# Last weight requests of an expert loop in order of use, with the second-last pair's down projection moved into its own turn

## Chip, core and metric

The kernel runs on one NeuronCore of a Trainium2 chip. The core has a matrix engine (TensorE, PE in the profile), a vector engine (VectorE, DVE), a scalar engine (ScalarE, ACT), GpSimd (POOL) and SyncE (SP), which here only issues transfers. Sixteen DMA engines serve the core's transfers. The engines run on their own and meet at semaphores. The metric is the device time of one execution in microseconds, lower is better.

## What is computed

One inference step of a one-layer hybrid decoder: latent attention and a Mamba-2 branch in parallel, then a mixture of experts. There are 256 prompt tokens and 8 sample tokens of width 1024, all in float32. The change touches only the mixture of experts, which is this, cut short:

```python
N_EXPERTS, TOP_K, D_MODEL, F_EXPERT = 64, 6, 1024, 256

def moe_ffn(h, p):
    t = h.reshape(b * s, d)
    ...                                   # combine: (tokens, experts), six weights per token
    gte = jnp.einsum('td,edf->tef', t, p['w_gate_e'])
    upe = jnp.einsum('td,edf->tef', t, p['w_up_e'])
    routed = jnp.einsum('tef,efd->td', jax.nn.silu(gte) * upe * combine[:, :, None], p['w_down_e'])
    shared = (jax.nn.silu(t @ p['w_gate_s']) * (t @ p['w_up_s'])) @ p['w_down_s']
    return (routed + shared).reshape(b, s, d)
```

Each expert has 2 MB of gate and up weights and 1 MB of down weights, so 64 experts are 192 MB that have to come from HBM in every execution.

## The kernel before

**Stages.** The kernel computes the mixer first, then the router, and from about 458 us on runs the expert loop over 32 pairs of experts (`NPAIR`), expert `e` of pair `q` being `2q` or `2q+1`. The work is done by hand-written programs, one per engine, that are ordered by their text alone. Nothing is scheduled by a planner.

**One pair on TensorE.** `turn_half` (L2298) transposes the pair's gathered rows of tokens; ScalarE copies them to `xt` (L2506). `gate_up(e)` (L2382) is the gate and the up projection of one expert, contracted over eight blocks of 128 (the trace has 32 matmuls for it, two for each of the program). ScalarE takes the Silu (L2515), VectorE multiplies (`hh`, L2606). `turn_inner` (L2392) transposes the product of both experts and VectorE copies it to `ht` (L2614). `down_half(q, h)` (L2322) is the down projection of the pair for columns `h*512` to `h*512+511`, 16 matmuls in the trace, contracted over two blocks of 128 (`k`); VectorE copies the result to `yo`, which the trace calls `sq` (L2562, `half_out`). `combine(n)` (L2333) multiplies it by the routing weights (`wmat`, L2579) and adds it to the tokens' sums in PSUM. GpSimd gathers the rows and weights ahead and scatters the samples' rows (L2237).

**Order on TensorE.** In turn `q` it is: gate and up of both experts of pair `q`; down of pair `q-1` (both halves); transposes of pair `q+1`; `turn_inner(q)`; combine of pair `q-1`. After the last turn come down and combine of pair 31. So down of a pair is always one turn late, and the steps from `gate_up` to `ht` have down of the pair before beside them.

**Weights.** There are six slots for gate/up weights and six for down weights (`SLOTS`, `DSLOTS`), which lie in buffers that are free by then. In the trace they are called `ring`, `slot_b`, `done_out` (two of gate/up, one of down), `slot_f`, `row_of` and `x`. SyncE's program (L2191 to L2213) issues the requests: at step `e` gate/up of expert `e+6` once `gate_up(e)` is done (`load_gu`, L1658), and at odd `e` the two down tiles of experts `e+3` and `e+4` once the slots are free (`load_dn`, L1666). The last four down tiles are issued in column halves by `load_dn_halves` (L1673): pair 30's at step 58, pair 31's at step 59, each half as 2 KB pieces, with a semaphore of its own for each half of a pair. A semaphore of a slot reaches its count when all sixteen DMA engines have written their part.

**Tail.** After the combine of pair 31, ScalarE squares, VectorE scales and adds the residual (L2704 to L2718), and the output is stored.

Of the kernel before, what the change touches and what calls it, by code (L numbers as in the profile page):

```python
# [21 lines left out]
D = 1024  # L22
KD = D // P
# [43 lines left out]
LB = 64  # L67
# [60 lines left out]
def build(nc, io):  # L128
    with ExitStack() as top:
# [1478 lines left out]
        with ExitStack() as moe:  # L1608
# [34 lines left out]
            first_half_in = [sem(f"first_half_in{i}", moe) for i in range(2)]  # L1643
            second_half_in = [sem(f"second_half_in{i}", moe) for i in range(2)]
# [23 lines left out]
            def load_dn_halves(sp, first):  # L1668
                sp.wait_ge(half_done, (first - DSLOTS) // 2 * 2 + 2)
                for h, landed in ((0, first_half_in), (1, second_half_in)):  # L1670
                    for e in (first, first + 1):
                        part = io["w_e"][e][:, GU:EW].rearrange("p (k c) -> p k c", k=2)[:, :, h * 512:(h + 1) * 512]
                        sp.dma_start(dn_w[e % DSLOTS][:, :, h * 512:(h + 1) * 512], part).then_inc(landed[first // 2 % 2], 16)  # L1673
# [434 lines left out]
            with ExitStack() as ph:  # L2108
# [80 lines left out]
                with nc.Block() as block:  # L2189
# [3 lines left out]
                    def _(sp):  # L2193
# [94 lines left out]
                    def _(pe):  # L2288
# [15 lines left out]
                        def down_half(q, h):  # L2304

                            pe.wait_ge(ht_ready, q + 1)
                            if q >= NPAIR - 2:
                                pe.wait_ge((first_half_in, second_half_in)[h][q % 2], 32)
                            for e in (2 * q, 2 * q + 1):
                                if q >= NPAIR - 2:  # L2310
                                    continue
# [12 lines left out]
                            mm.then_inc(half_done, 1)  # L2324

# [45 lines left out]
                        def gate_up(e):  # L2371
# [25 lines left out]
                        for q in range(NPAIR):  # L2397
                            for e in (2 * q, 2 * q + 1):
                                gate_up(e)
                            if q:  # L2400
# [14 lines left out]
                            if q:  # L2415
                                combine(2 * q - 2)
                                combine(2 * q - 1)
                            if q == 3:
# [12 lines left out]
                        for h in range(2):  # L2431
                            down_half(NPAIR - 1, h)
# [122 lines left out]
                    def _(dve):  # L2555
# [45 lines left out]
                        for q in range(NPAIR):  # L2601
# [5 lines left out]
                            if q:  # L2607
# [21 lines left out]
                            if q == NPAIR // 2:  # L2629
                                more = overflow(dve)  # L2630
                        weight_matrix(NPAIR - 1)
# [238 lines left out]
```

## Time and profile before

| | us |
|---|---|
| device time, median of 3 runs | 937.67 (936.11 to 937.75) |
| device time of the profiled execution | 937.63 |
| span of the profiled execution, first to last instruction | 935.5 |
| TensorE busy | 877.9 (94%) |
| VectorE, ScalarE, GpSimd busy | 328.7, 198.7, 154.4 |
| moved by DMA | 325.46 MB, mean 348 GB/s |

The time is 2.1 us above the span, for what lies before the first and after the last instruction. Busy time alone does not say what bounds a stretch. For that one reads which wait ends last in it (the chain that ended last), how busy the DMA engines were there, and what each transfer's consumer waited for.

### The profile page before, as it was taken

What the parts mean: (1) busy time and instruction counts of PE and PEld (TensorE: products, weight loads), DVE (VectorE), ACT (ScalarE), POOL (GpSimd) and SP (SyncE); (2) the same over time, 40 slices, a digit from 0 to 9 for tenths busy, and PEclk for the clock granted to TensorE, in tenths of its full rate; (3) what the DMA queues carried; (4) which work ended last, traced back from release to release, by engine and by line L of the source; (5) the groups of instructions that cost most, each with busy time, mean ns of one, the idle gap of its engine ahead of it and who ended that gap; (6) DMA issues with size and microseconds to landing.
All of it is one profiled execution on the core that took longest, in us unless ns stands there. A gap on an engine that the chain in (4) does not pass through costs nothing.

```text
span 935.5 us, 18107 instructions
## 1 busy us (share of the span) xinstructions
PE 877.9 (94%) x7475; PEld 571.9 (61%) x7475; DVE 328.7 (35%) x794; ACT 198.7 (21%) x507; POOL 154.4 (17%) x185
## 2 busy tenths in 40 slices
PE   5999999998889899999899999999999999989897
PEld 3888888875666668756755555554555554545452
DVE  2315580047334598536323212212122121212214
ACT  2000110316223299024111111111011111111112
POOL 0000000032377000000212122121221221212110
PEclk9999999999999799999999999999999999999999
DMA  9966766727499847999899999999999999999994
GB/s 363 388 231 245 282 258 242 297 94 260 153 335 349 329 161 259 410 415 397 330 417 421 421 420 421 418 417 425 417 423 417 422 419 420 421 422 420 421 401 156
DMA packets 61236, 325.46 MB, mean 348 GB/s; under 512 B 16321, under 2 KB 25394, under 8 KB 40610
## 3 DMA queue, kind: packets, MB, share of 16 engines
q1 hardware_dynamic: 47218, 305.53, 81.2%
q0 software_dynamic: 12176, 18.56, 5.8%
q8 instruction: 61, 1.00, 0.4%
q10 hardware_dynamic: 1760, 0.20, 0.2%
q14 instruction: 21, 0.17, 0.0%
HBM read 326.65 MB, written 15.81 MB: 366 GB/s over the span
## 4 chain that ended last, share of the span: by engine, by line
PE 35%; DMA 12%; SPq 2%; DVE 1%; issue 0%; ACT 0%
PE bank L2382 17%; PE bank L2322 9%; PE bank L2333 4%; DMA slot_b<-in_w_e 4%; DMA x<-in_w_e 4%; DMA row_of<-in_w_e 4%; PE bank L2298 2%; SPq L1658 1%; PE bank L2392 1%; PE bank L2368 1%; SPq L1666 1%; DVE slot_b L2704 0%; DVE slot_b L2712 0%; PE bank L2352 0%; ACT slot_b L2533 0%
## 5 line engine op out<-in xcount | busy, mean ns | idle before, releaser
L420 PE MATMUL bank<-h,ring 128*128 128x264 f32 x608 | 138.4, 388 | 0.5 <-PE bank L420 0.3
L420 PEld LDWEIGHTS bank<-h,ring 128*128 128x128 f32 x608 | 114.6, 190 | 21.9 <-issue 2.8
L2606 DVE TENSOR_TENSOR hh<-sge,bank 64x256 f32<-64x256 f32 x64 | 27.1, 423 | 257.0 <-ACT sge L2515 249.9
L1678 POOL DMA_INDIRECT xg<-tok_rows,tab_g x32 | 32.1, 1002 | 331.3 <-PE bank L2298 321.3
L2515 ACT ACTIVATE sge<-bank 64x256 f32<-64x256 f32 x64 | 24.1, 377 | 270.7 <-PE bank L2382 270.7
L2322 PE MATMUL bank<-ring,ht 128*32 128x512 f32 x320 | 72.5, 595 | 8.4 <-DMA x<-in_w_e 4.5
L2382 PE MATMUL bank<-done_out,xt 128*64 128x256 f32 x704 | 78.4, 381 | 0.8 <-DVE ht L2614 0.8
L2382 PE MATMUL bank<-ring,xt 128*64 128x256 f32 x672 | 77.2, 382 | 0.3 <-ACT xt L2506 0.3
L2562 DVE COPY sq<-bank 128x512 f32<-128x512 f32 x64 | 44.3, 691 | 73.1 <-PE bank L2322 73.1
L2382 PEld LDWEIGHTS bank<-done_out,xt 128*64 128x64 f32 x704 | 50.5, 137 | 30.3 <-issue 7.2
L2382 PEld LDWEIGHTS bank<-ring,xt 128*64 128x64 f32 x672 | 46.8, 137 | 34.9 <-issue 14.1
L2333 PE MATMUL bank<-sq,wmat 64*128 64x512 f32 x256 | 65.6, 609 | 0.0
L2506 ACT COPY xt<-bank 128x512 f32<-128x512 f32 x64 | 34.4, 589 | 133.7 <-PE bank L2298 133.7
L2322 PEld LDWEIGHTS bank<-ring,ht 128*32 128x32 f32 x320 | 18.0, 109 | 51.3 <-issue 51.3
L2298 PEld LDWEIGHTS bank<-con,xg 128*128 128x128 f32 x256 | 27.4, 141 | 28.6 <-issue 28.6
L2322 PE MATMUL bank<-done_out,ht 128*32 128x512 f32 x176 | 39.9, 595 | 4.6 <-DMA row_of<-in_w_e 4.6
L633 POOL DMA_DIRECT2D ring<-in_cache x12 | 7.2, 601 | 211.6 <-issue 201.6
L2382 PE MATMUL bank<-slot_b,xt 128*64 128x256 f32 x352 | 39.9, 379 | 0.4 <-DMA slot_b<-in_w_e 0.4
L2322 PE MATMUL bank<-slot_b,ht 128*32 128x512 f32 x176 | 39.9, 595 | 0.0
L2322 PE MATMUL bank<-row_of,ht 128*32 128x512 f32 x176 | 39.9, 595 | 0.0
L2298 PE MATMUL bank<-con,xg 128*128 128x128 f32 x256 | 34.9, 279 | 2.9 <-PEq L1728 1.8
L2244 POOL DMA_INDIRECT tok_j<-weight_tab,tok_i x32 | 32.2, 1006 | 26.9 <-issue 16.7
(489 smaller groups left out, 1313.1 us busy)
## 6 DMA issues: line engine op xcount, KB each, us to landing
ring<-in_w_units SPq DMA_DIRECT2D x25, 2048.0 KB, 11.5
done_out<-in_w_e SPq DMA_DIRECT2D x22, 2048.0 KB
ring<-in_w_e SPq DMA_DIRECT2D x20, 2048.0 KB
slot_b<-in_w_e SPq DMA_DIRECT2D x11, 2048.0 KB
slot_f<-in_w_e SPq DMA_DIRECT2D x10, 2048.0 KB
ring<-in_w_e SPq DMA_DIRECT2D x19, 1024.0 KB
slot_b<-in_w_e SPq DMA_DIRECT2D x10, 1024.0 KB
done_out<-in_w_e SPq DMA_DIRECT2D x10, 1024.0 KB
```

Of the source, the lines that this page charges most:

```text
L420: mm = pe.matmul(bank[:, t % NB, 0:T], w[:, j, k, :], h[:, k, :], start=(k == 0), stop=(k == KD - 1))
L1658: sp.dma_start(gu_at[e % SLOTS], io["w_e"][e][:, 0:GU]).then_inc(gu_in[e % SLOTS], 16)
L1678: pool.indirect_dma_start(xg[q % AHEAD][:, :], None, tok_rows, bass.IndirectOffsetOnAxis(ap=tab_g[:, q:q + 1].bitcast(U32), axis=0), bound ...
L2244: pool.indirect_dma_start(wv[:, q:q + 1], None, weight_tab, bass.IndirectOffsetOnAxis(ap=tab_w[:, q:q + 1].bitcast(U32), axis=0), bounds_c ...
L2298: mm = pe.transpose(bank[:, 5 + h, i * P:(i + 1) * P], xg[q % AHEAD][:, k * P:(k + 1) * P], ident)
L2322: mm = pe.matmul(bank[lo:lo + HB, 6 + h, :], ht[q % 2][:, e % 2 * 2 + k, l * HB:(l + 1) * HB], down_at(e)[:, k, h * 512:(h + 1) * 512], st ...
L2333: mm = pe.matmul(bank[:, 2 * l + h, :], wmat[q % 2][at, :], yo[q % NYO][at, h * 512:(h + 1) * 512], start=(q == 0), stop=(q == NPAIR - 1))
L2382: mm = pe.matmul(bank[c * LB:(c + 1) * LB, 4 + e % 2, 0:FE], xt[:, k, e % 2 * LB:(e % 2 + 1) * LB], gu_w[e % SLOTS][:, k, c * FE:(c + 1) * ...
L2506: act.copy(xt[:, KD // 2 * h:KD // 2 * (h + 1), :], bank[:, 5 + h, :].rearrange("p (k n) -> p k n", n=P)).then_inc(xt_ready, 1)
L2515: act.activation(sg[e % 2][:, :], bank[0:LB, 4 + e % 2, 0:FE], ACT.Silu).then_inc(sg_ready, 1)
L2562: dve.tensor_copy(yo[q % NYO][:, h * 512:(h + 1) * 512], bank[:, 6 + h, :]).then_inc(y_ready, 1)
L2606: dve.tensor_tensor(hh[e % 2][:, :], sg[e % 2][:, :], bank[LB:2 * LB, 4 + e % 2, 0:FE], ALU.mult).then_inc(hh_ready, 1)
```

## The change

Three things change, all at the end of the expert loop but one.

1. SyncE's order and its waits. For experts 8 to 61 it now waits, ahead of the gate/up request of expert `e+6`, until the gate/up tile of expert `e+4` has landed. The down tiles of pair 30 are requested whole and ahead of the gate/up tiles of experts 62 and 63. Expert 63's gate/up tile comes in two halves, by blocks of the contraction. The down tiles of pair 31 come last, split by `k` (4 KB pieces), first `k = 0` of both experts and then `k = 1`.
2. TensorE runs down of pair 30 in turn 30 itself, behind the combine of pair 29, and the combine of pair 30 between the two `gate_up` of turn 31.
3. Down of pair 31 runs over `k` outside and column halves inside. VectorE's program follows.

```diff
+            def landed_gu(sp, e):
+                sp.wait_ge(gu_in[e % SLOTS], 16 * gu_times(e))
+
+            def load_last_gu(sp, e):
+                sp.wait_ge(gu_done, e - SLOTS + 1)
+                for part, landed in ((slice(0, GU // 2), gu_in[e % SLOTS]), (slice(GU // 2, GU), last_gu_in)):
+                    sp.dma_start(gu_at[e % SLOTS][:, part], io["w_e"][e][:, part]).then_inc(landed, 16)
+
+            def load_last_dn(sp, first):
                 sp.wait_ge(half_done, (first - DSLOTS) // 2 * 2 + 2)
-                for h, landed in ((0, first_half_in), (1, second_half_in)):
+                for k in range(2):
                     for e in (first, first + 1):
-                        part = io["w_e"][e][:, GU:EW].rearrange("p (k c) -> p k c", k=2)[:, :, h * 512:(h + 1) * 512]
-                        sp.dma_start(dn_w[e % DSLOTS][:, :, h * 512:(h + 1) * 512], part).then_inc(landed[first // 2 % 2], 16)
+                        sp.dma_start(dn_w[e % DSLOTS][:, k, :], io["w_e"][e][:, GU + k * D:GU + (k + 1) * D]).then_inc(last_dn_in[k], 16)
...
                         for e in range(NE):
-                            if e + SLOTS < NE:
+                            if e + SLOTS < NE - 2:
+                                if e > 1:
+                                    landed_gu(sp, e + SLOTS - 2)
                                 load_gu(sp, e + SLOTS)
...
-                            if e == NE - 6:
-                                load_dn_halves(sp, NE - 4)
-                            if e == NE - 5:
-                                load_dn_halves(sp, NE - 2)
+                            if e == NE - 7:
+                                landed_gu(sp, NE - 4)
+                                for n in (NE - 4, NE - 3):
+                                    load_dn(sp, n)
+                                landed_gu(sp, NE - 3)
+                                load_gu(sp, NE - 2)
+                                sp.wait_ge(dn_in[(NE - 3) % DSLOTS], 16 * dn_times(NE - 3))
+                                load_last_gu(sp, NE - 1)
+                                landed_gu(sp, NE - 2)
+                                load_last_dn(sp, NE - 2)
...
+                        def down_last():
+                            q = NPAIR - 1
+                            pe.wait_ge(ht_ready, NPAIR)
+                            pe.wait_ge(y_ready, NE - 2)
+                            for k in range(2):
+                                pe.wait_ge(last_dn_in[k], 32)
+                                for h in range(2):
+                                    for e in (2 * q, 2 * q + 1):
...
+                                    if k == 1:
+                                        mm.then_inc(half_done, 1)
...
+                                if e == NE - 1 and k == KD // 2:
+                                    pe.wait_ge(last_gu_in, 16)
...
                         for q in range(NPAIR):
-                            for e in (2 * q, 2 * q + 1):
-                                gate_up(e)
-                            if q:
+                            gate_up(2 * q)
+                            if q == NPAIR - 1:
+                                combine(NE - 4)
+                                combine(NE - 3)
+                            gate_up(2 * q + 1)
+                            if 0 < q < NPAIR - 1:
                                 down_half(q - 1, 0)
...
-                            if q:
+                            if 0 < q < NPAIR - 1:
                                 combine(2 * q - 2)
                                 combine(2 * q - 1)
+                            if q == NPAIR - 2:
+                                for h in range(2):
+                                    down_half(q, h)
...
-                        for h in range(2):
-                            down_half(NPAIR - 1, h)
+                        down_last()
```

TensorE's program from the combine of pair 29 to the combine of pair 31, before (`ht0` and `wmat0` belong to even pairs, `ht1` and `wmat1` to odd ones; L2382 is `gate_up`, L2322 down, L2392 `turn_inner`, L2333 combine; the down rows come four times over for each pair):

```order
L2333 MATMUL bank<-sq,wmat1 128x512 x4
L2382 MATMUL bank<-done_out_4780,xt 64x256 x32
L2322 MATMUL bank<-ring,ht0 32x512 x2
L2322 MATMUL bank<-slot_b,ht0 32x512 x2
...
L2392 MATMUL bank<-con,hh0 128x64 x2
L2392 MATMUL bank<-con,hh1 128x64 x2
L2333 MATMUL bank<-sq,wmat0 128x512 x4
L2322 MATMUL bank<-done_out_4780,ht1 32x512 x2
L2322 MATMUL bank<-row_of_49,ht1 32x512 x2
...
L2333 MATMUL bank<-sq,wmat1 128x512 x4
```

The same stretch in the changed program, where L2412 is `gate_up`, L2335 and L2349 down, L2422 `turn_inner` and L2361 combine:

```order
L2361 MATMUL bank<-sq,wmat1 128x512 x4
L2335 MATMUL bank<-ring,ht0 32x512 x2
L2335 MATMUL bank<-slot_b,ht0 32x512 x2
...
L2412 MATMUL bank<-done_out_4780,xt 64x256 x16
L2361 MATMUL bank<-sq,wmat0 128x512 x4
L2412 MATMUL bank<-done_out_4780,xt 64x256 x16
L2422 MATMUL bank<-con,hh0 128x64 x2
L2422 MATMUL bank<-con,hh1 128x64 x2
L2349 MATMUL bank<-done_out_4780,ht1 32x512 x2
L2349 MATMUL bank<-row_of_49,ht1 32x512 x2
...
L2361 MATMUL bank<-sq,wmat1 128x512 x4
```

Down of pair 30 moved from behind both `gate_up` of turn 31 to ahead of them, the combine of pair 30 moved between them, and `turn_inner` of pair 31 now follows the last `gate_up` directly.

SyncE's last requests, from the gate/up tiles of experts 62 and 63 (before):

```order
L1658 DMA done_out_4780<-in_w_e 128x4096 x2
L1673 DMA ring<-in_w_e 128x2x512
L1673 DMA slot_b<-in_w_e 128x2x512
...
L1673 DMA done_out_4780<-in_w_e 128x2x512
L1673 DMA row_of_49<-in_w_e 128x2x512
```

and from the down tiles of pair 30 in the changed program:

```order
L1666 DMA ring<-in_w_e 128x2048
L1666 DMA slot_b<-in_w_e 128x2048
L1658 DMA done_out_4780<-in_w_e 128x4096
L1674 DMA done_out_4780<-in_w_e 128x2048 x2
L1680 DMA done_out_4780<-in_w_e 128x1024
L1680 DMA row_of_49<-in_w_e 128x1024
...
```

The bytes are the same. Pair 30's down tiles (`ring`, `slot_b`) moved ahead of the gate/up tiles of experts 62 and 63, and the pieces of the last pair's down tiles are rows of 1024 elements in place of two of 512.

## Rows read from the trace of the kernel before

**Rows 1.** The page: DMA busy tenths and rate in 40 slices of the span.

```profile
DMA  9966766727499847999899999999999999999994
GB/s 363 388 231 245 282 258 242 297 94 260 153 335 349 329 161 259 410 415 397 330 417 421 421 420 421 418 417 425 417 423 417 422 419 420 421 422 420 421 401 156
```

**Rows 2.** The chain that ended last (start us, us, what), from 738 us on.

```profile
738.64 38.73 DMA slot_b<-in_w_e
...
863.16 38.29 DMA x<-in_w_e
901.70 3.64 PE bank L2322 x32
905.34 1.02 PE bank L2298 x8
906.69 1.83 PE bank L2333 x8
908.52 7.06 PE bank L2382 x64
915.58 3.57 PE bank L2322 x32
919.15 0.33 PE bank L2392 x3
919.48 1.83 PE bank L2333 x8
921.32 3.57 PE bank L2322 x32
924.89 1.08 PE bank L2333 x4
```

**Rows 3.** Timeline of TensorE: `gate_up(61)` and down 29, with their waits in brackets.

```profile
896.56 3.67 PE L2382 MATMUL bank<-slot_b,xt 128*64 128x256 f32 x32 [0.35 <-DMA slot_b<-in_w_e]
...
901.70 0.62 PE L2322 MATMUL bank<-ring,ht 128*32 128x512 f32 x2 [1.46 <-DMA x<-in_w_e]
```

**Rows 4.** Windows: length, busy of PE, PEld, DVE, ACT, POOL; clock, DMA share, GB/s.

```profile
905.00:910.00 5.00, 5.00 (x38) 2.98 (x36) 1.30 (x2) 1.07 (x2) 0.92 (x1) 1.00 0.88 339
910.00:914.00 4.00, 4.00 (x40) 2.68 (x38) 0.42 (x1) 0.38 (x1) 0.00 (x0) 1.00 1.03 381
916.00:918.00 2.00, 2.00 (x24) 0.64 (x20) 1.18 (x3) 1.49 (x3) 0.00 (x0) 1.00 0.71 266
918.00:920.00 2.00, 2.00 (x20) 0.71 (x14) 0.97 (x3) 0.00 (x0) 0.00 (x0) 1.00 0.33 122
920.00:922.40 2.40, 2.40 (x19) 0.83 (x20) 0.78 (x3) 0.00 (x0) 0.91 (x1) 1.00 0.14 41
```

**Rows 5.** The request of the very last piece (SyncE, `row_of`), and its landing.

```profile
L1673 SPq DMA_DIRECT2D row_of<-in_w_e x1: 1217/1217/1217, 911.0 to 911.0; - x1
...
DMA to landing us min/median/max: 11.3/11.3/11.3
```

**Rows 6.** First pair, timeline: from `gate_up` to `ht` with no down beside it.

```profile
462.97 3.65 PE L2382 MATMUL bank<-slot_b,xt 128*64 128x256 f32 x32
467.64 1.06 PE L2298 MATMUL bank<-con,xg 128*128 128x128 f32 x8 [1.01 <-DVE hh L2606]
468.63 0.46 PE L2392 MATMUL bank<-con,hh 64*128 64x64 f32 x4
469.13 0.61 DVE L2614 COPY ht<-bank 128x256 f32<-128x256 f32 x1 [1.64 <-PE bank L2392]
469.89 2.38 PE L2382 MATMUL bank<-done_out,xt 128*64 128x256 f32 x20 [0.80 <-DVE ht L2614]
```

**Rows 7.** Page, DMA issues: KB each, median us from issue to landing.

```profile
x_rows<-in_x_rows SPq DMA_DIRECT2D x1, 1024.0 KB, 7.3
w_uv<-in_w_uv SPq DMA_DIRECT2D x1, 512.0 KB, 9.2
w_sd<-choice_rows SPq DMA_DIRECT2D x1, 192.0 KB, 2.9
```

More of the change, by code:

```diff
@@ L1642, in build @@
             half_done, gu_done = sem("half_done", moe), sem("gu_done", moe)
-            first_half_in = [sem(f"first_half_in{i}", moe) for i in range(2)]
-            second_half_in = [sem(f"second_half_in{i}", moe) for i in range(2)]
+            last_gu_in, last_dn_in = sem("last_gu_in", moe), [sem(f"last_dn_in{k}", moe) for k in range(2)]
+            spare_in = sem("spare_in", moe)
             x_in = [sem(f"xg_in{i}", moe) for i in range(AHEAD)]
@@ L1666, in load_dn @@
                 sp.dma_start(dn_at[e % DSLOTS], io["w_e"][e][:, GU:EW]).then_inc(dn_in[e % DSLOTS], 16)
-            def load_dn_halves(sp, first):
+            def landed_gu(sp, e):
[5 more added lines that the diff above has]
+            def load_last_dn(sp, first):
                 sp.wait_ge(half_done, (first - DSLOTS) // 2 * 2 + 2)
-                for h, landed in ((0, first_half_in), (1, second_half_in)):
+                for k in range(2):
                     for e in (first, first + 1):
-                        part = io["w_e"][e][:, GU:EW].rearrange("p (k c) -> p k c", k=2)[:, :, h * 512:(h + 1) * 512]
-                        sp.dma_start(dn_w[e % DSLOTS][:, :, h * 512:(h + 1) * 512], part).then_inc(landed[first // 2 % 2], 16)
+                        sp.dma_start(dn_w[e % DSLOTS][:, k, :], io["w_e"][e][:, GU + k * D:GU + (k + 1) * D]).then_inc(last_dn_in[k], 16)
             def gather(pool, q):
@@ L2306, in down_half @@
                             pe.wait_ge(ht_ready, q + 1)
-                            if q >= NPAIR - 2:
-                                pe.wait_ge((first_half_in, second_half_in)[h][q % 2], 32)
+                            if q == NPAIR - 2:
+                                pe.wait_ge(xt_ready, NE)
                             for e in (2 * q, 2 * q + 1):
-                                if q >= NPAIR - 2:
-                                    continue
                                 if e == EXTRA:
@@ L2324, in down_half @@
                             mm.then_inc(half_done, 1)
+                        def down_last():
[6 more added lines that the diff above has]
+                                    for e in (2 * q, 2 * q + 1):
+                                        for l in range(2):
+                                            lo = l * LB + e % 2 * HB
+                                            mm = pe.matmul(bank[lo:lo + HB, 6 + h, :], ht[q % 2][:, e % 2 * 2 + k, l * HB:(l + 1) * HB],
+                                                           dn_w[e % DSLOTS][:, k, h * 512:(h + 1) * 512], start=(k == 0), stop=(k == 1))
+                                    if k == 1:
+                                        mm.then_inc(half_done, 1)
                         def combine(n):
@@ L2414, in _ @@
                             turn_inner(q)
-                            if q:
+                            if 0 < q < NPAIR - 1:
                                 combine(2 * q - 2)
                                 combine(2 * q - 1)
+                            if q == NPAIR - 2:
+                                for h in range(2):
+                                    down_half(q, h)
                             if q == 3:
@@ L2606, in _ @@
                                 dve.tensor_tensor(hh[e % 2][:, :], sg[e % 2][:, :], bank[LB:2 * LB, 4 + e % 2, 0:FE], ALU.mult).then_inc(hh_ready, 1)
-                            if q:
+                            if 0 < q < NPAIR - 1:
                                 weight_matrix(q - 1)
@@ L2630, in _ @@
                                 more = overflow(dve)
+                            if q == NPAIR - 2:
+                                weight_matrix(q)
+                                half_out(2 * q)
+                                half_out(2 * q + 1)
                         weight_matrix(NPAIR - 1)
```

## The prediction, made before the changed kernel was run

> **What bounds the kernel now.** I read the end of the span first, with the chain that ended last, then the DMA engines' share beside it, and then single waits.
>
> The page's slices show DMA at nine tenths or more from about 468 us to 912 us, near 420 GB/s [rows 1]. Up to 738 us the chain is TensorE's own work. From there it runs through down tiles that were requested some 38 us before they were used [rows 2]: the weights have become the slower side. The last such link is the second tile of pair 29, asked for at 863.16 us and landed 38.29 us later, at 901.45. TensorE had waited 1.46 us for it [rows 2, 3].
>
> After 901.70 us the chain has no transfer in it any more. It is TensorE without a break: down 29, transposes, `turn_inner`, combine 29, both `gate_up` of turn 31, down 30, `turn_inner`, combine 30, down 31, until 924.89 [rows 2]. That is 23.19 us of work behind one landing. Behind it stand the last combine and a tail of vector work that the change leaves alone.
>
> The transfers run beside that chain. After the tile of pair 29 the queue still holds 8 MB (2 + 2 for the gate/up tiles of 62 and 63, 4 for the down tiles of pairs 30 and 31). The last piece lands at 911.0 + 11.3 = 922.3 us [rows 5], so 8 MB took 922.3 - 901.45 = 20.85 us, 2.6 us per MB. TensorE began down 31 at 921.32, one column half before that last landing. So both sides end within a microsecond or two of each other, and TensorE's is the one that counts.
>
> **1. Requests in order of use.** It moves no bytes, and the clock of the queue is the slowest of the sixteen DMA engines, since a tile is there only when all have written. At 2.6 us per MB after 901.45 the changed order gives: down 30 landed at 906.7, gate/up 62 at 911.9, the two halves of 63 at 914.5 and 917.1, down 31 with `k = 0` at 919.7 and `k = 1` at 922.3. The 2 KB pieces go away: they ran at 381 GB/s [rows 4] against 421 before [rows 1], which is 11.0 against 10.0 us for 4.19 million bytes. No row shows weights in 4 KB pieces in this place. If those run like the large ones, the last landing comes 1.0 us earlier, at 921.3; if like the 2 KB ones, half of that saving stays. I take 922.3 to 921.3, and it will not matter, by the sum below.
>
> **2. The waits for `landed_gu`.** They hold SyncE back, and behind them stand the later gate/up and down requests. When expert `e+4` has landed, the queue still holds gate/up `e+5` and two down tiles, 4 MB or 10.4 us of the slowest engine's work. At the three last gates it holds 4 MB, then 4 MB, then for expert 63 only gate/up 62, 2 MB or 5.2 us, and for the last down tiles the 2 MB of expert 63. A gate costs nothing while the time from a request to its first bytes is below what is queued. The shortest row is 2.9 us from issue to landing for 192 KB; a 1 MB transfer of 7.3 us less its own 2.6 gives 4.7 [rows 7]. Both are under 5.2, so I put the cost at 0. The far end is under the rivals.
>
> The Trainium skill speaks against such gates (DMA: Bandwidth & Descriptors, Rules for kernel authors): issue a DMA early and wait for it late, so that its fixed cost overlaps. [...]
>
> **3. Down 30 in turn 30.** The 3.57 us move from behind the two `gate_up` to ahead of them. TensorE is free for it at about 908.5 and its tiles are there at 906.7. `gate_up(62)` then starts at 908.5 + 3.6 = 912.1, with its tile landed at 911.9: no wait, but only 0.2 us to spare. It ends at 915.6, combine 30 (1.83) at 917.5, and `gate_up(63)` can run to 921.0; its second half landed at 917.1 and is wanted at 919.2. So the work itself costs nothing and gains nothing: TensorE was never idle after 901.70.
>
> **4. What the move uncovers.** This is the term that decides. Before, ScalarE's Silu and VectorE's product for experts 62 and 63 ran beside down 30, and the copy to `ht` beside combine 30; only `turn_inner`'s 0.33 us stood in the chain [rows 2]. In the changed order `gate_up(63)` is followed by `turn_inner(31)` and that by down 31, with nothing between. The first pair of the loop shows what this costs, because it too has no down beside it. TensorE idles 1.01 us for `hh`, then has 0.46 us of `turn_inner`, then idles 0.80 us until `ht` is copied [rows 6]. I leave out the 1.06 us of transposes of that pair, for turn 31 has none; without them the copy would start at once after `turn_inner`. Sum 1.01 + 0.46 + 0.80 = 2.27 us, less the 0.33 that was there already: **+1.94 us**. From below, the 0.80 could be partly the copy alone, 0.61 us, so +1.75; from above add 0.3 us for the two switches between `gate_up` and combine, +2.2. I take 1.94, which is the nearest row for the very same steps.
>
> **5. Down 31 by `k`.** It lets `k = 0` start before `k = 1` has landed. Down 31 would start at 921.0 + 2.27 = 923.3, and by then both parts have landed (922.3 at the latest). The `k` split buys nothing; 32 matmuls take 3.57 us as before, to 926.8. Finishing the first column half late costs nothing either: it is complete half of a `k` pass, 0.9 us, before the end, and VectorE's copy fits in that, so combine 31 starts as early after down as before.
>
> **Sum.** Against the profiled execution (span 935.5, time 937.63, which is 0.04 below the median of the runs): 0 + 0 + 0 + 1.94 + 0 gives a span of 937.4 and a time of 939.6. The end of down 31 moves from 924.89 to 926.8. The transfers alone would have allowed 922.3 + 1.8 (the `k = 1` half) = 924.1. The change prepares for a DMA-bound end, and by these rows the end is bound by TensorE's chain.
>
> **The rivals.**
>
> **Slow engines catch up (not slower).** What counts is the slowest DMA engine. The share falls to 0.88, 0.71, 0.33 and 0.14 before the last landing [rows 4], so on average an engine had 0.6 + 0.6 + 1.3 + 2.1 = 4.6 us less to do or was held off. If the engines share one limit, holding back the fast ones, as `landed_gu` does, gives their bandwidth to the slow one, and every late tile lands up to 4.6 us earlier, pair 29's too. TensorE's chain then starts up to 4.6 us earlier. The end is 939.6 - 4.6 = 935.0 at best; it beats the old kernel from 1.94 us on. For it: the waits since 738 us all went to the slowest engine. Against it: while some engines had already finished, the others were no faster. The rate per share was 339/0.88 = 385 and 266/0.71 = 375 GB/s, the 381/1.03 = 370 of full activity hardly differs, and the small pieces explain the level [rows 4]. The Trainium skill (HBM Reference, Specifications) says that a core streaming alone is bounded by its 16 DMA engines at about 425 GB/s; the 420 and 421 of [rows 1] agree, and by that there is nothing to inherit. Chance 0.13, most of it at 935.0 to 937.5.
>
> **The chain starts a little earlier by chance (about no change).** The landing of pair 29 is the slowest of sixteen engines and may shift by a microsecond with code that runs otherwise; the runs before lie 1.6 us apart. With 0.5 to 2 us earlier the time is 937.6 to 939.1. Chance 0.22.
>
> **The gates starve the queue (slower).** If a new request needs more than the 5.2 us that are queued, gate/up 63 and the last down tiles come late. The far row is 9.2 us to landing for 512 KB [rows 7], 7.9 without its own 1.3. Then each of the last two gates opens a gap of 2.7 us, `k = 1` lands at 927.7, down ends at 929.6, 2.8 later than in my sum: 942.4. It decides once a gap makes `k = 1` land after 925.0. Chance 0.10.
>
> **How the numbers follow.** My own case, 939.6 with its own range 938.6 to 941.0, has 0.55; of that 0.40 lies above the bound of slower and 0.15 below. A measurement of this kernel can tell about 0.2%, 1.9 us, from no change, so the bound stands at 939.5, almost at my number. Faster (below 935.8): 0.08, 0.07 of the first rival and 0.01 of the second. Same: 0.42 (0.06 of the first rival, 0.21 of the second, 0.15 of my case). Slower: 0.50 (0.40 of my case, 0.10 of the third rival). The range for 8 in 10 runs from 936.4, inside the first rival, to 941.8, short of the third's end.
>
> **What would show it.** Right: TensorE idle by about 1.0 us ahead of L2422 and 0.8 us ahead of L2349 at the very end, with no DMA named as the releaser of either; down 29 starting at 901 to 902; down 31 ending near 926.8; the last down piece landed 1 us or more before its use. Wrong: down 29 starting at 900 or earlier (the first rival); a wait of `gate_up` 62 or 63 or of L2349 for a DMA (starved queue, or tile 62 late past its 0.2 us); DMA share well below 1 before 900 us, which would mean that the gates cost in the middle of the loop.

## The result

| | before | changed |
|---|---|---|
| device time, median | 937.62 us (935.68 to 939.28, 16 runs) | 940.55 us (937.25 to 943.21, 16 runs) |
| ratio to before, 95% interval | | 1.0035 (1.0025 to 1.0046) |
| profiled execution, time and span | 937.63 and 935.5 us | 943.20 and 941.1 us |

The change made the kernel slower by 0.35%, 2.9 us. The forecast was 939.6 us, 2.0 us slower. The profiled execution of the changed kernel lies at the top of its runs, 5.6 us above the one of before. These 5.6 us have to be taken apart before anything in them is called an effect of the change.

The page of the changed kernel, for [rows 1]:

```profile
PE 877.7 (93%) x7475; PEld 570.5 (61%) x7475; DVE 328.6 (35%) x794; ACT 198.7 (21%) x507; POOL 154.2 (16%) x185
GB/s 362 407 236 226 304 220 277 260 132 218 160 342 344 332 141 286 415 416 391 324 416 421 422 417 424 416 421 424 417 422 419 420 417 420 420 421 419 418 370 116
```

The work and the rate in the loop are as before. The chain that ended last in the changed kernel, for [rows 2] (L2335 and L2349 are down, L2412 `gate_up`, L2422 `turn_inner`, L2361 combine, L2550 the Silu, L2641 the product, L2649 the copy to `ht`):

```profile
882.19 21.05 DMA x<-in_w_e
903.48 3.64 PE bank L2335 x32
907.12 1.02 PE bank L2313 x8
908.47 1.84 PE bank L2361 x8
910.31 3.57 PE bank L2335 x32
913.88 3.60 PE bank L2412 x32
917.48 1.92 PE bank L2361 x8
919.40 3.63 PE bank L2412 x32
923.05 0.39 ACT sge L2550
923.46 0.43 DVE hh L2641
923.94 0.47 PE bank L2422 x4
924.43 0.62 DVE ht L2649
925.10 5.34 PE bank L2349 x32
930.43 1.11 PE bank L2361 x4
```

Three things differ from before.

- Down 29 began at 903.48 in place of 901.70: 1.8 us.
- From there to the start of down 31 it took 925.10 - 903.48 = 21.62 us, before 921.32 - 901.70 = 19.62: 2.0 us. This is the uncovered chain.
- Down 31 took 5.34 us in place of 3.57: 1.8 us.

Their sum is 5.6 us, the difference of the spans. What follows down 31 takes 10.6 us before and 10.7 us now.

The gap as the timeline of the changed kernel has it, with TensorE's idle time in brackets, for [rows 6]:

```profile
923.94 0.46 PE L2422 MATMUL bank<-con,hh 64*128 64x64 f32 x4 [0.94 <-DVE hh L2641]
...
925.10 0.62 PE L2349 MATMUL bank<-done_out,ht 128*32 128x512 f32 x2 [0.70 <-DVE ht L2649]
```

The windows of the changed kernel (columns as in [rows 4]: length, five engines, granted clock, DMA share, GB/s) say why down 31 was slow:

```profile
905.00:910.00 5.00, 5.00 (x40) 2.39 (x32) 2.15 (x4) 1.07 (x2) 0.92 (x1) 1.00 0.71 266
922.00:924.00 2.00, 1.06 (x11) 0.47 (x8) 0.42 (x1) 0.93 (x2) 0.00 (x0) 1.00 0.09 29
924.00:926.00 2.00, 1.30 (x12) 0.55 (x16) 0.96 (x3) 0.93 (x2) 0.00 (x0) 0.93 0.31 98
926.00:928.00 2.00, 2.00 (x16) 0.49 (x12) 0.00 (x0) 0.00 (x0) 0.00 (x0) 0.50 0.00 0
```

TensorE was idle for 0.94 and 0.70 us around 924. Less than a microsecond into down 31 its granted clock fell to 0.50, the lower of its two levels (1.2 in place of 2.4 GHz). No transfer was waited for there, and from 926 us on the DMA share is 0. In before the clock stood at 1.00 in the same work. The last piece of weights, for [rows 5] (its request was at 914.46):

```profile
L1680 SPq DMA_DIRECT2D row_of<-in_w_e x2: 427/429/431, 913.5 to 914.5; - x2
...
DMA to landing us min/median/max: 4.8/7.4/9.1
```

914.46 + 9.1 = 923.6, 1.5 us ahead of down 31, and 20.3 us after the landing of pair 29's tile (903.23), within the forecast 19.9 to 20.85.

### The profile page after: what moved, and what is told of

Its sections match the earlier page's. It is cut to its first block, busy times and chain, and to the rows that moved or that the text cites. A ratio compares the mean times of both kernels' runs of the same rounds, so it can differ in the third digit from the quotient of the medians.

```text
span 941.1 us, 18165 instructions
## 1 busy us (share of the span) xinstructions
PE 877.7 (93%) x7475; PEld 570.5 (61%) x7475; DVE 328.6 (35%) x794; ACT 198.7 (21%) x507; POOL 154.2 (16%) x185
## 4 chain that ended last, share of the span: by engine, by line
DMA 39%; PE 10%; issue 1%; DVE 1%; ACT 0%; SPq 0%
DMA ring<-in_w_e 25%; DMA done_out<-in_w_e 12%; PE bank L2412 5%; PE bank L2335 2%; DMA x<-in_w_e 2%; PE bank L2361 1%; PE bank L2313 1%; PE bank L2349 1%; PE bank L2422 0%; DVE slot_b L2743 0%; DVE slot_b L2751 0%; DVE ht L2649 0%; DVE hh L2641 0%; ACT sge L2550 0%; ACT slot_b L2568 0%
## 5 line engine op out<-in xcount | busy, mean ns | idle before, releaser
L2641 DVE TENSOR_TENSOR hh<-sge,bank 64x256 f32<-64x256 f32 x64 | 27.0, 422 | 257.9 <-ACT sge L2550 250.5
L2550 ACT ACTIVATE sge<-bank 64x256 f32<-64x256 f32 x64 | 24.2, 378 | 276.6 <-PE bank L2412 276.6
L2335 PE MATMUL bank<-ring,ht 128*32 128x512 f32 x320 | 72.5, 595 | 8.6 <-DMA x<-in_w_e 4.5
L2412 PE MATMUL bank<-done_out,xt 128*64 128x256 f32 x704 | 78.6, 381 | 0.8 <-DVE ht L2649 0.8
L2412 PE MATMUL bank<-ring,xt 128*64 128x256 f32 x672 | 77.2, 382 | 0.3 <-ACT xt L2541 0.3
L2412 PEld LDWEIGHTS bank<-done_out,xt 128*64 128x64 f32 x704 | 50.4, 137 | 31.0 <-issue 7.2
L2412 PEld LDWEIGHTS bank<-ring,xt 128*64 128x64 f32 x672 | 46.8, 137 | 34.9 <-issue 14.1
L2361 PE MATMUL bank<-sq,wmat 64*128 64x512 f32 x256 | 65.5, 609 | 0.0
L2335 PEld LDWEIGHTS bank<-ring,ht 128*32 128x32 f32 x320 | 18.0, 109 | 51.9 <-issue 51.9
L2335 PE MATMUL bank<-done_out,ht 128*32 128x512 f32 x160 | 36.3, 595 | 4.8 <-DMA row_of<-in_w_e 4.8
L2412 PE MATMUL bank<-slot_b,xt 128*64 128x256 f32 x352 | 39.9, 379 | 0.6 <-DMA slot_b<-in_w_e 0.6
L2335 PE MATMUL bank<-slot_b,ht 128*32 128x512 f32 x176 | 39.9, 595 | 0.0
L2313 PE MATMUL bank<-con,xg 128*128 128x128 f32 x256 | 34.9, 279 | 3.2 <-PEq L1735 2.2
L2335 PE MATMUL bank<-x,ht 128*32 128x512 f32 x160 | 36.3, 595 | 0.0
```

Source lines behind the costliest of these rows:

```text
L2313: mm = pe.transpose(bank[:, 5 + h, i * P:(i + 1) * P], xg[q % AHEAD][:, k * P:(k + 1) * P], ident)
L2335: mm = pe.matmul(bank[lo:lo + HB, 6 + h, :], ht[q % 2][:, e % 2 * 2 + k, l * HB:(l + 1) * HB], down_at(e)[:, k, h * 512:(h + 1) * 512], st ...
L2361: mm = pe.matmul(bank[:, 2 * l + h, :], wmat[q % 2][at, :], yo[q % NYO][at, h * 512:(h + 1) * 512], start=(q == 0), stop=(q == NPAIR - 1))
L2412: mm = pe.matmul(bank[c * LB:(c + 1) * LB, 4 + e % 2, 0:FE], xt[:, k, e % 2 * LB:(e % 2 + 1) * LB], gu_w[e % SLOTS][:, k, c * FE:(c + 1) * ...
L2550: act.activation(sg[e % 2][:, :], bank[0:LB, 4 + e % 2, 0:FE], ACT.Silu).then_inc(sg_ready, 1)
L2641: dve.tensor_tensor(hh[e % 2][:, :], sg[e % 2][:, :], bank[LB:2 * LB, 4 + e % 2, 0:FE], ALU.mult).then_inc(hh_ready, 1)
```

## How the experiments are read

All eleven kernels have the same program ahead of down 29, but for the requests. Its start is set by a landing, and it wandered between 899.6 and 903.6 us over the profiles, whatever the kernel was. The stretch from it to the end of the span repeats to 0.1 us for kernels with the same turns, unless the clock falls or a transfer is waited for (33.8 us in before and e6; 35.9 in e1 and e9; 37.5 to 37.6 in the changed kernel, e8 and e5). So each profile gives a clean number, and the medians show how much of it stands out of the scatter of the times, which is several microseconds. The ratio is to before in the same session, with its 95% interval.

| kernel | start of down 29 | from there to the end | down 31 | clock in down 31 | ratio of times |
|---|---|---|---|---|---|
| before | 901.70 | 33.8 | 3.57 | upper | 1 |
| changed | 903.48 | 37.6 | 5.34 | lower in part | 1.0035 (1.0025 to 1.0046) |
| e1, the same | 901.79 | 35.9 | 3.64 | upper | 1.0029 (1.0013 to 1.0045) |
| e8, the same | 900.65 | 37.5 | 5.34 | lower in part | 1.0014 (0.9993 to 1.0035) |
| e5, no gates | 899.66 | 37.5 | 5.34 | lower in part | 1.0033 (1.0020 to 1.0045) |
| e2, kept busy | 899.60 | 38.1 | 3.57 | upper | 1.0050 (1.0031 to 1.0068) |
| e9, busy, sized | 903.31 | 35.9 | 3.64 | upper | 1.0017 (0.9998 to 1.0035) |
| e10, one gap | 902.29 | 34.5 | 3.64 | upper | 0.9996 (0.9980 to 1.0013) |
| e3, filled | 902.77 | 34.0 | 3.57 | upper | 1.0000 (0.9987 to 1.0014) |
| e6, gates only | 903.60 | 33.8 | 3.57 | upper | 1.0002 (0.9986 to 1.0018) |
| e11, pieces only | 900.59 | 34.9 | 3.57 | upper | 1.0001 (0.9982 to 1.0020) |
| e4, requests only | 901.67 | 38.0 | 3.57 | upper | 1.0037 (1.0023 to 1.0051) |
| e7, turns only | 902.55 | 44.8 | 5.34 | lower in part | one run, 949.47 us |

The theory after the result was: the moved turns cost 2.0 us always, and the two idle waits that they uncover also let the clock fall in many executions (theory A). Against it stood the landing gates (rival B) and a down 31 that was slow for another reason (rival C).

## The changed kernel again

No edit. It ran once more in each of two later sessions.

> The changed kernel once more, so that the others of this call have it on the same chip. Its first profiled execution was 943.2 us, near the top of its 16 runs (937.3 to 943.2). Three terms made its 5.6 us: down 29 began 1.8 us later, the uncovered chain behind the last gate/up cost 2.0, and down 31 took 5.34 us in place of 3.57 because TensorE's granted clock was at the lower level for part of it. Theory A (the two idle waits before down 31 cost their own 2 us always, and the lower clock on top in many executions): median 1.5 to 4 us above before, wide spread. Rival B (the landing gates in SyncE's program make the landings late): down 29 begins late in this profile again, at 903 us or later.

> The changed kernel a third time, as the neighbour of the others in this call. Expected: 940.4 us median, 2.5 to 3 above before, spread of some 5 us; down 31 takes either about 3.6 us or about 5.3 us in the profile.

Measured: 940.20 us beside 937.66 for before in the first, 938.29 beside 937.45 in the second. The chains around down 31, first of e1, then of e8:

```profile
901.79 3.64 PE bank L2335 x32
...
923.41 3.64 PE bank L2349 x32
```

```profile
900.65 3.64 PE bank L2335 x32
...
922.27 5.34 PE bank L2349 x32
```

From down 29 to down 31 it is 21.62 us in all three profiles of the changed kernel. Down 31 takes 3.64 us in one and 5.34 us in two. The windows of e8 show the lower clock in the same place:

```profile
922.00:924.00 2.00, 1.73 (x16) 0.64 (x20) 0.57 (x3) 0.12 (x1) 0.00 (x0) 0.84 0.00 0
924.00:926.00 2.00, 2.00 (x14) 0.44 (x8) 0.00 (x0) 0.00 (x0) 0.00 (x0) 0.50 0.00 0
```

Down 29 began at 901.79 and 900.65, where before had 901.70. So the late start of the first profile did not come back, and rival B lost its support; its own experiments stand below under the gates. The last of the three sessions has a small ratio whose interval takes in 1. Before itself ran from 933.4 to 944.2 us there. The means of the runs differ by 3.0, 2.6 and 1.4 us; weighted by their scatter that is 2.4 us slower, 1.7 to 3.1.

## The gaps filled with useful work

```diff
                             gate_up(2 * q)
-                            if q == NPAIR - 1:
-                                combine(NE - 4)
-                                combine(NE - 3)
                             gate_up(2 * q + 1)
...
+                            if q == NPAIR - 1:
+                                combine(NE - 4)
                             turn_inner(q)
...
+                            if q == NPAIR - 1:
+                                combine(NE - 3)
```

> The changed kernel with the combine of pair 30 moved: its first half ahead of the inner transposes of pair 31, its second half behind them, so that both gaps have 0.9 us of needed work in them. Theory A: the uncovered chain shrinks from 2.0 to 0.1 to 0.4 us and the clock stays up, so the median falls by 2.5 to 3.5 us, to that of before within 1 us. Rival B (gates, landings): it would stay 1 us or more above before. If the end is bound by the last landing: no gain beyond 1 us.

Measured: 937.72 us, ratio 1.0000. The chain of e3 from the last combine of pair 30 on:

```profile
913.16 7.06 PE bank L2412 x64
920.22 1.06 PE bank L2361 x4
921.28 0.27 PE bank L2422 x3
921.55 0.98 PE bank L2361 x4
922.53 3.57 PE bank L2349 x32
```

TensorE has no idle time left there, and no step of VectorE or ScalarE stands in the chain. From down 29 to the end of down 31 it is 926.10 - 902.77 = 23.33 us, 0.14 more than before. The gates, the order of the requests, the halves and the `k` split are all still in this kernel. What the moved turns uncovered was the loss, and the rest of the change neither costs nor gains anything beyond the interval of e3, 1.2 us below before to 1.3 above.

## One of the two gaps filled

```diff
                             gate_up(2 * q + 1)
...
+                            if q == NPAIR - 1:
+                                combine(NE - 4)
+                                combine(NE - 3)
                             turn_inner(q)
```

(The combine between the two `gate_up` is gone, as in e3.)

> The changed kernel with the whole combine of pair 30 (1.9 us) behind the last gate/up and ahead of the inner transposes of pair 31: the wait for the product is covered, the wait for the copy to ht is not. Theory A: the chain from down 29 to the end of down 31 is 0.3 + 0.7 = 1.0 to 1.1 us longer than that of before, against 2.07 in the changed kernel; median 0.8 to 1.2 us above before if one short gap lets the clock stay, up to 2.5 above if it alone makes it fall.

Measured: 937.69 us, ratio 0.9996, and the clock stayed at the upper level. The chain of e10:

```profile
919.74 1.92 PE bank L2361 x8
921.66 0.25 PE bank L2422 x4
921.93 0.62 DVE ht L2649
922.60 3.64 PE bank L2349 x32
```

The profile's stretch is 34.5 us, 0.7 more than before; 1.0 to 1.1 were expected. The `turn_inner` behind a combine costs 0.25 us, not 0.46, which I had counted into the gap. The time does not show the 0.7 us: its interval reaches from 1.9 us below before to 1.2 above.

## TensorE kept busy in the gaps

```diff
+                        def busy(n):
+                            for i in range(n):
+                                pe.matmul(bank[0:LB, 7, 0:FE], xt[:, 0, 0:LB], gu_w[(NE - 1) % SLOTS][:, 0, 0:FE], start=True, stop=True)
...
                         def down_last():
                             q = NPAIR - 1
+                            busy(4)
...
+                            if q == NPAIR - 1:
+                                busy(5)
                             turn_inner(q)
```

e9 has `busy(1)` and `busy(2)` in these places.

> The changed kernel with small matmuls added on TensorE in its two gaps of turn 31: five behind the last gate/up, ahead of the inner transposes, and four behind these, ahead of down 31. They write a region of PSUM that down 31 overwrites. The waits stay, the engine is just not idle in them. Theory A: TensorE's clock stays at the upper level through down 31, which takes 3.6 us again in the profile; the uncovered 2 us remain, so the median is 1 to 1.8 us below the changed kernel and still some 1.5 to 2 us above before. If the clock had no part (rival C, down 31 was slow by chance, as from contention): no difference from the changed kernel.

Measured: 941.64 us, ratio 1.0050 (1.0031 to 1.0068). A median below the changed kernel had been expected; it is 1.4 us above (940.20 in the same session), with intervals that overlap. The chain of e2, where L2341 is the added work and L2354 down 31:

```profile
919.12 2.15 PE bank L2341 x10
921.27 0.39 PE bank L2427 x4
921.66 1.87 PE bank L2341 x8
923.53 3.57 PE bank L2354 x32
```

The clock stayed up and down 31 took 3.57 us. But the added work took 2.15 and 1.87 us where the waits were 0.94 and 0.70. It pushed down 31 back by 2.3 us, more than the clock gives. I had sized it wrongly: a small matmul takes 0.21 us here, not the 0.11 of `gate_up`'s row (7.06 us for 64). So e9 came, with 0.86 and 0.43 us.

> The changed kernel with added matmuls in the two gaps again, now sized by the profile of the first try, where the ten matmuls of the trace took 2.15 us in a gap of 0.94 and the eight 1.87 in one of 0.70: two added matmuls (four in the trace, 0.86 us) in the first gap and one (0.43 us) in the second. They delay nothing that waits longer. Theory A (uncovered chain 2.0 us plus a lower clock in many executions): median 0.5 to 1.3 us below the changed kernel, down 31 at 3.6 us in the profile. Rival C (clock has no part in the median): equal to the changed kernel within 0.3 us, and the slow down 31 comes back.

The chain of e9:

```profile
903.31 3.64 PE bank L2335 x32
...
924.93 3.64 PE bank L2354 x32
```

924.93 - 903.31 = 21.62 us, the number of the changed kernel, so this time the added work delayed nothing. Down 31 took 3.64 us. The stretch is 35.9 us as in e1 and 1.7 below e8. The time says nothing: 940.18 against 938.29 us in the same session, where 0.5 to 1.3 us less had been expected, both with intervals 0.4% wide. The expectation for the median failed. Whether the clock has a part in the median is not shown.

What the profiles show is this. With both gaps bare the clock was lower in down 31 in four of five profiles (changed, e5, e7, e8, not e1). With one or both filled or with the old turns it was never lower there (before, e2, e3, e4, e6, e9, e10, e11: none of eight). Where it falls it costs 5.34 - 3.64 = 1.70 us. The Trainium skill (TensorE: Matmul & The Clock Gate, Part 1) says that the array's clock is gated between 1.2 and 2.4 GHz by how busy it has been. The rows agree in kind; that a fall can follow idle waits of 0.94 and 0.70 us is this case's finding. Single waits for a transfer show how this compares. The loop has many of up to 1.91 us, and in the thirteen profiles the granted clock stayed at 1.00 from 480 to 900 us behind all of them but one, which was the longest, 2.23 us, in e3 (first its timeline, then the window behind it):

```profile
871.92 0.62 PE L2335 MATMUL bank<-ring,ht 128*32 128x512 f32 x2 [2.23 <-DMA slot_b<-in_w_e]
```

```profile
873.00:876.00 3.00, 3.00 (x19) 0.90 (x15) 0.69 (x1) 0.00 (x0) 0.00 (x0) 0.51 1.04 437
```

The first pair of the loop has the nearest case. Its two waits, 1.01 and 0.80 us in [rows 6], have 1.5 us of work between them, and in twelve of the thirteen profiles the `gate_up` behind them took 7.13 us at the upper clock. In the one of e10 it took 8.81, so the same program can go either way. The two waits with 0.46 us of small transposes between them were followed by a fall in four profiles of five, far more often than these, and no single wait of up to 1.91 us was.

## The requests without the moved turns

The edit takes the old order of TensorE's and VectorE's programs (down and combine of pair 30 back in turn 31, as in before) with SyncE's new program and `down_last`:

```diff
-                            if 0 < q < NPAIR - 1:
+                            if q:
                                 down_half(q - 1, 0)
...
-                            if q == NPAIR - 2:
-                                for h in range(2):
-                                    down_half(q, h)
```

> Only the requests of the change (order, landing gates, halves of gate/up 63, last down tiles by k with down 31 over k outside), with TensorE's and VectorE's old turns: down 30 behind both gate/up of turn 31, combine 30 behind the inner transposes. Theory A (the moved turns are the cost): time of before within 0.8 us. Rival B (the gates cost): 1 us or more above before, down 29 beginning later than 901.7 us by the same amount.

Measured: 940.94 us, ratio 1.0037. My expectation (within 0.8 us of before) was wrong, and the prediction's own landing times could have told me so. The timeline of e4:

```profile
901.67 0.62 PE L2333 MATMUL bank<-ring,ht 128*32 128x512 f32 x2 [1.46 <-DMA x<-in_w_e]
...
911.33 8.46 PE L2410 MATMUL bank<-done_out,xt 128*64 128x256 f32 x64 [2.84 <-DMA done_out<-in_w_e]
```

With the down tiles of pair 30 ahead of it, the gate/up tile of expert 62 lands at about 911.3, and the old turns want it at 908.5. That is 9.9 us after pair 29's tile; four MB at 2.6 us each would be 10.4, so the order explains it and the gates are not needed for it. TensorE waits 2.84 us. The clock fell during that wait too (granted clock 0.66 from 910 to 912 us, 0.50 from 912 to 914): both `gate_up` took 8.46 us in place of 7.06. 2.84 + 1.40 = 4.2 us, and the stretch is 38.0 us against 33.8. The start of down 29 is unchanged, so this is not rival B either.

## The pieces alone

Old turns, old order of the requests, no gates. Only the halves of gate/up 63, the whole tiles of pair 30 and the `k` split remain:

```diff
+                            if e == NE - 7:
+                                load_last_gu(sp, NE - 1)
                             if e == NE - 6:
-                                load_dn_halves(sp, NE - 4)
+                                for n in (NE - 4, NE - 3):
+                                    load_dn(sp, n)
                             if e == NE - 5:
-                                load_dn_halves(sp, NE - 2)
+                                load_last_dn(sp, NE - 2)
```

> The old turns, the old order of the last requests and no landing gates; only the pieces are new: expert 63's gate/up in two parts of the contraction, the down tiles of pair 30 whole, those of pair 31 by k with down 31 over k outside. By 2.6 us per MB behind the last tile of pair 29, both tiles of pair 30 have landed at 917.0 us and down 30 is wanted at 915.5 (by the times of before), so it waits 1.5 us, and down 31 no more: median 1.0 to 1.6 us above before. If the column halves of 2 KB rows had cost more than they gave: at or below before.

Measured: 938.32 us, ratio 1.0001 (0.9982 to 1.0020). The chain of e11:

```profile
879.46 35.79 DMA slot_b<-in_w_e
915.50 3.64 PE bank L2328 x32
...
921.30 3.57 PE bank L2342 x32
```

Its down 30 waited 1.02 us for the whole tile of pair 30, 1.5 were expected, and the stretch is 34.9 us, 1.1 more than before. So the landing times by 2.6 us per MB are good to about half a microsecond, and in this profile the column halves of before are worth 1 us. The `k` split has nothing to give here either: nothing waits between down 30 and down 31 for a transfer. The time's interval cannot tell 1 us from nothing.

## The moved turns with the old requests

TensorE's and VectorE's programs of the changed kernel, with SyncE's of before. `down_half(30, h)` and `down_last` wait for the old column halves:

```diff
+                            if q == NPAIR - 2:
+                                pe.wait_ge((first_half_in, second_half_in)[h][q % 2], 32)
```

> The new turns on TensorE and VectorE with the old requests: down 30 in turn 30 now waits for column halves that are still requested behind gate/up 63. By the landing times of before, the second half of pair 30 lands at 917.0 us, so down 30 ends at about 918.8 and from there 3.5 + 1.8 + 3.5 + 2.3 + 3.6 us follow: down 31 ends near 933.5, some 8.5 us later than in before, and the time is near 946, or 948 if the clock falls too. It shows that the new turns need the new order of requests. If landing times were not what holds down 30, it would be like the changed kernel, 940.5.

Measured: 949.47 us, in a single run; 946 or 948 had been expected. The timeline of e7:

```profile
915.19 1.07 PE L2339 MATMUL bank<-ring,ht 128*32 128x512 f32 x2 [5.82 <-DMA slot_b<-in_w_e]
...
931.35 0.96 PE L2355 MATMUL bank<-done_out,ht 128*32 128x512 f32 x2 [0.70 <-DVE ht L2653]
```

Down 30 waits 5.82 us for pieces that lie behind gate/up 63 in the queue. The clock fell in that wait (0.61 from 914 to 916 us), down 30 took 4.93 us, and it fell again behind the gaps. The sum against the 33.8 us of before is 5.8 (wait) + 1.4 (down 30) + 2.0 (uncovered chain) + 1.8 (down 31) = 11.0, measured 44.8 - 33.8 = 11.0. Together with e4 this shows that turns and requests need each other: by the profiles either part alone has a longer stretch (38.0 and 44.8 us) than both together (35.9 to 37.6). In the times only e7 stands out; e4's ratio of 1.0037 cannot be told from the changed kernel's 1.0029 in the same session.

## The gates

e5 is the changed kernel without any wait for a landing in SyncE's program:

```diff
-                                if e > 1:
-                                    landed_gu(sp, e + SLOTS - 2)
                                 load_gu(sp, e + SLOTS)
...
-                                landed_gu(sp, NE - 4)
...
-                                landed_gu(sp, NE - 3)
...
-                                sp.wait_ge(dn_in[(NE - 3) % DSLOTS], 16 * dn_times(NE - 3))
...
-                                landed_gu(sp, NE - 2)
```

> The changed kernel without any wait for a landing in SyncE's program; order and pieces of the requests stay. Theory A (gates cost nothing, as the slowest DMA engine always has some MB queued): median equal to the changed kernel within 0.8 us. Rival B (gates delay landings): 1 us or more below the changed kernel.

Measured: 940.60 us beside 937.15, ratio 1.0033, as the changed kernel has it. The chain of e5:

```profile
860.75 38.66 DMA x<-in_w_e
899.66 3.64 PE bank L2329 x32
...
921.28 5.34 PE bank L2343 x32
```

e6 is before with the gates only:

```diff
                             if e + SLOTS < NE:
+                                if e > 1:
+                                    sp.wait_ge(gu_in[(e + SLOTS - 2) % SLOTS], 16 * gu_times(e + SLOTS - 2))
                                 load_gu(sp, e + SLOTS)
```

> The old kernel with only the landing gates added in the loop (gate/up of expert e+6 is requested when that of e+4 has landed, now for experts 62 and 63 too); turns, order and column halves as before. Theory A: equal to before within 0.5 us. Rival B (gates cost): 1 us or more above before. Rival of the prediction (fast DMA engines held back give their bandwidth to the slowest): up to some us below before.

Measured: 937.28 us beside 937.15, ratio 1.0002 (0.9986 to 1.0018). The chain of e6:

```profile
882.42 20.93 DMA x<-in_w_e
903.60 3.64 PE bank L2324 x32
...
923.21 3.57 PE bank L2324 x32
```

The gates work: the last tile of pair 29 was asked for 20.93 us before its landing where it had been 38.29 in [rows 2], and 38.66 again without them. They moved no landing that could be told from the scatter, and the stretch of e6 is before's, 33.8 us. The nine profiles with gates began down 29 at 902.1 us on average and the four without (before, e5, e7, e11) at 901.1, each group spread over 3 to 4 us. The interval of e6, 1.3 us below before to 1.7 above, leaves room for a cost or a gain of about one microsecond, and not for more than 1.7. In the changed kernel the DMA share at 905 to 910 us is 0.71 where [rows 4] have 0.88, so some engines idled ahead of the last requests. The last landing still came 20.3 us after pair 29's, 20.85 in before.

## Why the prediction came out as it did

The time, 940.55 us, lies in the range of 936.4 to 941.8, and slower was the likeliest of the three. By steps:

- **What bounds the end.** Right. Behind the landing of pair 29's tile no transfer holds the chain. e3 keeps all requests of the change and comes back to before.
- **1, requests.** Right. The landing times held: no wait of `gate_up` 62 or 63 or of down 31 for a transfer in the changed kernel, and the last landing 20.3 us after pair 29's.
- **2, gates at 0.** Right as far as e5 and e6 can tell, to about 1.7 us. The first rival (slow engines catch up, up to 4.6 us earlier) and the third (starved queue, 2.8 us later) found nothing for them there.
- **3, down 30 in its own turn.** Right for the work: it began as soon as combine 29 was done. What I did not draw from my own landing times is how firmly turns and requests are tied; e4 ran against an expectation that forgot it.
- **4, the uncovered chain, +1.94 us.** Measured 2.0 us (21.62 against 19.62) in the profiles of the changed kernel, e1, e8, e5 and e9. The mechanism was right; that the size agrees to 0.1 us is in part luck. The gap behind the last `gate_up` is 2.07 us less the 0.33 of before, 1.74, which is 0.20 less than forecast, and the split of the two `gate_up` by the combine adds 0.26 (3.60 + 1.92 + 3.63 against 7.06 + 1.83), which I had put into the upper bound only. The two misses cancel.
- **5, down 31, 3.57 us as before.** This step failed. The term was the duration of down 31, taken as 32 matmuls at the clock of before. In the profile it is 5.34 us, since the granted clock fell to the lower level behind the two idle waits. It was 5.34 in four of the five profiles with both gaps bare and 3.64 in the other. I had not asked what an idle TensorE triggers. The row that I took the waits from gave no sign of it, as behind it the clock was at its upper level in before, but its two waits had 1.5 us of work between them and the new ones 0.46; the price of the clock belonged into the bounds of term 4. The sign that down 31 would end near 926.8 failed with it: it ended at 930.4, 1.8 us of that by the clock and 1.8 by the late start of down 29.
- **The start of down 29.** I forecast 901 to 902 for the changed kernel and its profile had 903.48. It is scatter: 899.6 to 903.6 over all kernels. The second rival (a start that is early by chance) is real in size, but it moves both kernels alike. It also spoils a sign that I had named for the first rival, a start at 900 or earlier: e2 with gates and e5 without them both began at 899.6 or 899.7.

The median moved by 2.9 us in the first session, by 2.5 and 0.8 us in the later ones. The 2.0 us of term 4 lie just below the first interval (2.3 to 4.3 us) and inside the other two, and inside the 1.7 to 3.1 of all three together. A fall of the clock in every execution would make it 3.7, which lies outside. Whether what is above 2.0 us comes from a fall in some of the executions stays open, as e9's time did not come down with it. So the forecast of 939.6 came near 940.55 with a term missing whose share in the median nobody has measured.

## What to carry to other kernels

Before a step is moved on a saturated engine, list which latencies it was covering; here the moved down projection had hidden a Silu, a product and a copy, 1.6 us of waits (0.94 and 0.70), and the transfers that the change was about had no part in the loss. Where a gap is opened, put the next independent piece of work in it, one on each side of a short dependent step; that took the loss back (e3, ratio 1.0000, 0.9987 to 1.0014). And where the device time scatters by more than the effect, measure in each profile from a fixed event (here the start of down 29) to the end, which repeated to 0.1 us where the clock and the waits were the same.

## What the runs showed that was not expected

- TensorE's granted clock can fall after two idle waits as short as 0.94 and 0.70 us with 0.46 us of work between them (changed, e5, e7, e8, but not e1), and the next work then took 5.34 in place of 3.64 us. In the first pair, with 1.01 and 0.80 us and 1.5 us of work between, it fell in one profile of thirteen (e10). Single waits of up to 1.91 us (e11) in the loop were not followed by it in any profile, nor was the one of 0.70 us in e10, nor in this place were gaps with 0.86 and 0.43 us of added work in them (e9).
- Waits for transfers of 2.23 us (e3), 2.84 us (e4) and 5.82 us (e7) were followed by it too: the granted clock was 0.51 from 873 to 876 us, and work took 8.46 for 7.06 us and 4.93 for 3.57 us.
- Holding back requests until earlier ones had landed, so that a tile was asked for 20.93 us ahead of its landing in place of 38.29, showed neither a cost nor a gain (e6, ratio 1.0002, 0.9986 to 1.0018).
